# Reordered attention heads and early expert slots in a two-block transformer kernel

## The diff under test

Heads go in the order 8, 0, 9, 1, 10, 2, 11, 3, 4, 5, 6, 7, the result of a head is taken by VectorE one step later, and the differential half is squared, normalised and transposed while the last plain heads are still at work. The xv products go between the two halves' transposes. The second tile's norm factor of the expert layer no longer waits for a fourth query chunk. The first head's key scores come before the second query product, and VectorE's scaled copy of the input comes after the first two selections. The select of a head is cut in four parts between dot products. The first 8 slots (of tile 0) are not made into diagonals: VectorE multiplies their rows by the weights and adds them to the residual, which frees their buffers; slots 8 to 15 use the same eight buffers. Low parts of the query weights are put between indirect issues.

```diff
-FIRST_LO = 10
-FIRST_GATHERS = 8
-BUFFER = [s % 11 if s < 55 else (s - 44) % GATHERS for s in range(SLOTS)]
+FIRST_LO = 8
+EARLY = 8
+LO_AT = {2: 8, 4: 9, 6: 10, 8: 13, 10: 14, 12: 15, 16: 15 + RING}
+PARTS_AT = [5, 8, 11, 14]
+BUFFER = [s % 8 if s < 2 * EARLY else (s - 8) % 11 if s < 60 else (s - 49) % GATHERS for s in range(SLOTS)]
+QUERY_ORDER = [("query", 0), ("sub", 0), ("query", 1)]
+for _h in range(2, PEER_H):
+    QUERY_ORDER += [("query", _h), ("sub", _h - 1)]
+QUERY_ORDER.append(("sub", PEER_H - 1))
-MEMORY_STEPS = {("xk", 0): 2, ("xk", 1): 5, ("xk", 2): 8, ("xk", 3): 12, ("xv", 0): 16}
+HEAD_ORDER = [8, 0, 9, 1, 10, 2, 11, 3, 4, 5, 6, 7]
+MAP_ORDER = [m for unit in HEAD_ORDER for m in maps_of(unit)]
+MIX_ORDER = [2, 3, 0, 1]
+MEMORY_STEPS = {("xk", 0): 2, ("xk", 1): 5, ("xk", 2): 8, ("xk", 3): 11, ("xv", 0): 16}
...
# used_by
+            elif slot < EARLY:
+                eng.wait_ge(S("row_added"), slot + 1)
...
# TensorE
-            memory(16)
-            pe.wait_ge(S("att_normed"), 1)
-            for g in range(4):
-                turn(("mixT", g), ...)
+            for half in range(2):
+                pe.wait_ge(S("att_normed"), half + 1)
+                for g in MIX_ORDER[2 * half:2 * half + 2]:
+                    turn(("mixT", g), ...)
+                if half == 0:
+                    memory(16)
...
# ScalarE
+                if step == 11:
+                    att_square(range(8, 12), slice(512, 1024))
...
+            for kind, h in QUERY_ORDER:
+                if kind == "query":
...
+                else:
+                    sub_out(h)
+                    if h == 4:
+                        gate_exps(0)
+                        gate_exps(1)
+                    if 5 <= h < 7:
+                        for ins in weights(BATCH * (h - 5), BATCH):
+                            ins.then_inc(S("early_weights"), 1)
...
# GpSimd
+            pool.wait_ge(S("att_sums"), 1)
+            rsqrt(o_rs[:, 16:24], o_ss[:, 16:24], 1.0 / 128, S("att_rstd"))
             pool.wait_ge(S("att_sums"), 2)
             rsqrt(o_rs[:, 0:16], o_ss[:, 0:16], 1.0 / 64, S("att_rstd"))
-            rsqrt(o_rs[:, 16:24], o_ss[:, 16:24], 1.0 / 128, S("att_rstd"))
-            norm("ffn")
+            lo_parts(LAST["w_out"] + 1)
+            norm_tile("ffn", 0)
+            lo_parts(LAST["w_out"] + 3)
+            norm_tile("ffn", 1)
             lo_parts(FIRST["query"] + FIRST_LO - 1)
...
             for slot in range(SLOTS):
-                if slot == FIRST_GATHERS:
-                    lo_parts(LAST["query"] + RING)
+                if slot in LO_AT:
+                    lo_parts(FIRST["query"] + LO_AT[slot])
...
# VectorE
+            def add_row(slot):
+                dve.wait_ge(S("early_weights"), slot + 1)
...
+                v.scalar_tensor_tensor(xs[:, 0, :], rows_buf[BUFFER[slot]][:, D:2 * D], w_slot[:, slot:slot + 1],
+                                       xs[:, 0, :], ALU.mult, ALU.add).then_inc(S("row_added"), 1)
...
+            for u in range(2):
+                for part in range(4):
+                    select(u, part)
...  # then the scaled copy of the input into xn
             for u in range(UNITS):
                 for k in range(PEER_K):
-                    if k == PEER_K // 2 and u + 2 < UNITS:
-                        select(u + 2)
+                    slot = u * PEER_K + k
+                    if k in PARTS_AT and u + 2 < UNITS:
+                        select(u + 2, PARTS_AT.index(k))
...
+                    if slot == BATCH:
+                        finish_gates(0)
+                    if k == (13 if u == 0 else 3) and u + 1 < UNITS:
+                        finish_gates(u + 1)
+                    if slot in (EARLY, EARLY + BATCH):
+                        for early in range(slot - EARLY, slot - EARLY + BATCH):
+                            add_row(early)
+                    dot(slot)
```

More of the change, by code:

```diff
@@ L144, in plan @@
         if step < 12:
-            for m in maps_of(step):
+            for m in maps_of(HEAD_ORDER[step]):
                 add(("score", m))
         if 3 <= step < 15:
-            add(("pT", step - 3))
+            add(("pT", HEAD_ORDER[step - 3]))
         if step >= 4:
-            add(("pv", step - 4))
+            add(("pv", HEAD_ORDER[step - 4]))
+    for g in MIX_ORDER[:2]:
+        add(("mixT", g))
     for keys, _, _ in memory_work(16):
@@ L153, in plan @@
             add(key, chunk)
-    for g in range(4):
+    for g in MIX_ORDER[2:]:
         add(("mixT", g))
@@ L157, in plan @@
     norm("ffn")
[L158 to L162, removed]
+    for kind, h in QUERY_ORDER:
+        add((kind, h), FIRST["query"] + 2 * h + 1 if kind == "query" else None)
     for half in range(2):
@@ L258, in split_order @@
         else:
-            keys += [(name, g) for g in range(2 if name in ("reT", "sbT") else 4)]
+            keys += [(name, g) for g in (MIX_ORDER if name == "mixT" else range(2 if name in ("reT", "sbT") else 4))]
     return {key: i + 1 for i, key in enumerate(keys)}
@@ L359, in build @@
         ghead = stats(8)
-        gain_rows = A(31488, 1024)
+        gain_rows = A(7168, 1024)
         queryT = A(6144, 1024).rearrange("p (h w t) -> p h w t", h=2, w=2)
@@ L453, in used_by @@
                 eng.wait_ge(result_done, at[("y", slot // n_tile, 1)][2])
+            elif slot < EARLY:
+                eng.wait_ge(S("row_added"), slot + 1)
             else:
-                eng.wait_ge(S("slot_used"), slot - slot // n_tile + 1)
+                eng.wait_ge(S("slot_used"), slot - EARLY - slot // n_tile + 1)
         class Own:
@@ L634, in turn_probs @@
                 if u < 8:
-                    pe.wait_ge(S("exps"), u + 1)
+                    pe.wait_ge(S("exps"), MAP_ORDER.index(u) + 1)
                 else:
@@ L664, in _ @@
                 if step < 12:
-                    for m in maps_of(step):
+                    for m in maps_of(HEAD_ORDER[step]):
                         score(m)
                 if 3 <= step < 15:
-                    turn_probs(step - 3)
+                    turn_probs(HEAD_ORDER[step - 3])
                 if step >= 4:
-                    u = step - 4
+                    u = HEAD_ORDER[step - 4]
                     g, w, h = (4, 64, u) if u < 8 else (5, 128, u - 8)
@@ L673, in _ @@
                     attend(("pv", u), pT[:, u, :], [proj1[g][:, t, h * w:(h + 1) * w] for t in range(TT)], w)
-            memory(16)
-            pe.wait_ge(S("att_normed"), 1)
-            for g in range(4):
-                turn(("mixT", g), [att[:, t, k * P:(k + 1) * P] for k in (2 * g, 2 * g + 1) for t in range(TT)])
+            for half in range(2):
+                pe.wait_ge(S("att_normed"), half + 1)
+                for g in MIX_ORDER[2 * half:2 * half + 2]:
+                    turn(("mixT", g), [att[:, t, k * P:(k + 1) * P] for k in (2 * g, 2 * g + 1) for t in range(TT)])
+                if half == 0:
+                    memory(16)
             for n in range(2):
@@ L695, in sub_scores @@
                 mm.then_inc(result_done, 1)
-            for h in range(PEER_H + 1):
-                if h < PEER_H:
+            for kind, h in QUERY_ORDER:
+                if kind == "query":
                     transposed("query", h, normed("ffn") if h == 0 else None, h_1)
-                if h > 0:
-                    sub_scores(h - 1)
+                else:
+                    sub_scores(h)
             for t in range(TT):
@@ L706, in _ @@
                 n_tile = PEER_H * PEER_K
-                for i in range(n_tile):
+                first = 0 if t else EARLY
+                for i in range(first, n_tile):
                     slot = t * n_tile + i
@@ L710, in _ @@
                         natural("xv", 4, 1, h_, FIRST["xv1"] - 4)
-                    pe.wait_ge(S("diag_made"), slot + 1)
+                    pe.wait_ge(S("diag_made"), slot - EARLY + 1)
                     for half in range(2):
@@ L714, in _ @@
                                        rows_buf[BUFFER[slot]][:, D + 512 * half:D + 512 * half + 512],
-                                       start=(i == 0), stop=(i == n_tile - 1))
+                                       start=(i == first), stop=(i == n_tile - 1))
                         if i == n_tile - 1:
@@ L949, in exps @@
             def exps(m):
-                act.wait_ge(S("maxes"), m + 1)
+                act.wait_ge(S("maxes"), MAP_ORDER.index(m) + 1)
                 nc.scalar.activation(pm[:, m, 0:P], pm[:, m, 0:P], ACT.Exp, bias=nmax[:, 2 * m:2 * m + 1],
@@ L968, in memory_out, with att_square, mix_hi @@
                     park(keys, name, n)
+            def att_square(units, cols):
+                for u in units:
+                    wait_evacuated(act, ("pv", u))
+                nc.scalar.activation(xn[:, :, cols], att[:, :, cols], ACT.Square).then_inc(S("att_squares"), 1)
+            def mix_hi(g):
+                ks = (2 * g, 2 * g + 1)
```

(161 more changed lines are left out.)

## The program it belongs to

```python
# block 1, attention
a = plain_attention(mq, mk, mv)                  # 8 heads x 64
b = (softmax(s1) - lam * softmax(s2)) @ dv       # 4 heads x 128
x = x + concat(rms(a), rms(b) * 0.8) @ w_out
# block 1, experts: per token 8 heads x 16 experts = 128 slots
h = rms_norm(x, ffn_norm)
q = h @ w_query                                  # 8 heads x 2 x 128
sc = q . sub_keys                                # 8 heads x 2 x 128 keys
top 16 of each half -> 256 sums -> top 16 -> experts, gates = softmax
w = gates * gelu(h . expert_down[experts])
x = x + sum(w * expert_up[experts])              # rows of 1024
```

## Baseline

| what | value |
|---|---|
| median of three runs | 1474.99 us (1472.27 to 1475.25) |
| the profiled execution | 1471.86 us, its span 1470.1 us |
| TensorE busy | 1254.2 us (85%) |
| GpSimd busy | 904.9 us (62%) |
| VectorE busy | 801.9 us (55%) |
| ScalarE busy | 597.7 us (41%) |
| software (indirect) DMA queue | 36864 packets, 268.45 MB, 44.2% of 16 engines' span |
| low parts on GpSimd (L1175) | 226, 2578 ns each |
| indirect issues on GpSimd (L1222), first kind | 224, 1142 ns each |
| dot products on VectorE (L1492) | 224, 1264 ns each |

### Profiler output for the unedited kernel

One profiled execution on the slowest core, in us unless ns is written; L12 is line 12 of the kernel. 1 busy time (PEld: TensorE's weight loads), 2 busy tenths in 40 slices (PEclk: granted clock), 3 DMA queues, 4 the chain that ended last, 5 costly groups with the idle time before them and its releaser, 6 DMA issues.

```text
span 1470.1 us, 17338 instructions
## 1 busy us (share of the span) xinstructions
PE 1254.2 (85%) x5876; PEld 891.1 (61%) x5876; DVE 801.9 (55%) x1514; ACT 597.7 (41%) x1249; POOL 904.9 (62%) x541
## 2 busy tenths in 40 slices
PE   7798697787976887787777787999999989999997
PEld 6577587533432333333333333689999968799886
DVE  5654427467677766677777744342254452268401
ACT  5455353423431333333323322345655435555432
POOL 6972568563536544444443452396878765599985
PEclk9998798899988998888989899999999999999999
DMA  7442257799999999999999999265554744455663
GB/s 266 130 150 86 82 184 259 301 412 419 373 421 420 420 421 420 421 420 421 420 421 420 418 420 399 84 191 167 172 158 133 227 141 131 130 173 187 199 187 100
DMA packets 72942, 400.68 MB, mean 273 GB/s; under 512 B 8096, under 2 KB 8352, under 8 KB 39712
## 3 DMA queue, kind: packets, MB, share of 16 engines
q0 software_dynamic: 36864, 268.45, 44.2%
q1 hardware_dynamic: 33696, 123.35, 26.5%
q10 hardware_dynamic: 2304, 7.85, 1.5%
HBM read 396.48 MB, written 3.15 MB: 272 GB/s over the span
## 4 chain that ended last, share of the span: by engine, by line
PE 29%; issue 18%; POOL 18%; DVE 17%; DMA 15%; ACT 2%; POOLq 0%; ACTq 0%; DVEq 0%
POOL w_lo L1175 15%; DMA arena<-in_experts,arena 11%; PE bank L713 9%; PE bank L526 6%; PE bank L527 6%; PE bank L528 6%; DVE arena L1492 4%; DMA late_rows<-in_experts,arena 4%; DVE arena L1440 1%; DVE arena L1444 1%; DVE arena L1442 1%; POOL arena L1222 1%; DVE arena L1443 1%; POOL stat L1149 1%; DVE arena L1439 1%
## 5 line engine op out<-in xcount | busy, mean ns | idle before, releaser
L1175 POOL TENSOR_TENSOR w_lo<-ring,w_hi 128x1024 fp32r<-128x1024 f32 x226 | 577.2, 2578 | 171.9 <-ACT w_hi L863 171.5
L713 PE MATMUL bank<-arena,diag 128*128 128x512 f32 x896 | 438.6, 648 | 117.0 <-ACT diag L1027 116.8
L1222 POOL DMA_INDIRECT arena<-in_experts,arena x224 | 255.7, 1142 | 288.4 <-PE bank L713 234.7
L713 PEld LDWEIGHTS bank<-arena,diag 128*128 128x128 f32 x896 | 183.2, 208 | 368.2 <-issue 231.0
L1492 DVE CUSTOM_DVE_ANT_0 arena<-arena 128x1024 f32<-128x1024 f32 x224 | 277.7, 1264 | 162.3 <-DMA arena<-in_experts,arena 158.5
L863 ACT ACTIVATE w_hi<-ring 128x1024 fp32r<-128x1024 f32 x228 | 240.6, 1059 | 215.3 <-PE bank L528 164.0
L526 PE MATMUL bank<-hT_hi,w_hi 128*128 128x256 f32 x736 | 210.4, 286 | 5.0 <-DVE hT_lo L1257 2.7
L527 PE MATMUL bank<-hT_lo,w_hi 128*128 128x256 f32 x736 | 209.1, 284 | 0.0
L528 PE MATMUL bank<-hT_hi,w_lo 128*128 128x256 f32 x736 | 209.0, 284 | 0.0
L1018 ACT ACTIVATE arena<-arena 128x4 f32<-128x4 f32 (+1 forms) x66 | 13.6, 205 | 441.2 <-DVE arena L1492 441.1
L526 PEld LDWEIGHTS bank<-hT_hi,w_hi 128*128 128x128 f32 x736 | 142.1, 193 | 6.3 <-issue 5.1
(11 more groups left out here) (231 smaller groups left out, 1772.9 us busy)
## 6 DMA issues: line engine op xcount, KB each, us to landing
ring<-in_stream SPq DMA_DIRECT2D x228, 512.0 KB, 3.5
arena<-in_experts,arena POOLq DMA_INDIRECT x224, 17.3
kv_park<-arena ACTq DMA_DIRECT2D x8, 256.0 KB, 4.5
arena<-kv_park ACTq DMA_DIRECT2D x1, 2048.0 KB, 8.8
x_res<-in_x SPq DMA_DIRECT2D x2, 512.0 KB, 5.2
arena<-in_mem SPq DMA_DIRECT2D x1, 1024.0 KB, 11.4
arena<-in_sub_keys ACTq DMA_DIRECT2D x1, 1024.0 KB, 6.2
out<-arena SPq DMA_DIRECT2D x2, 512.0 KB, 2.6
```

The costliest lines, as they stand in the source:

```text
L713: mm = pe.matmul(y_banks[half][:, :], diag[:, slot % DIAGS, :], rows_buf[BUFFER[slot]][:, D + 512 * half:D + 512 * half + 512], start=(i = ...
L1175: nc.gpsimd.tensor_tensor(w_lo[:, slot, :], ring[:, slot, :], w_hi[:, slot, :].bitcast(F32), ALU.subtract).then_inc(S("lo_made"), 1)
L1222: nc.gpsimd.indirect_dma_start(out=rows_buf[b], out_offset=None, in_=experts, in_offset=bass.IndirectOffsetOnAxis(ap=expert_u[:, slot:slot ...
```

## On the chip

The edit hardly moved the run time (-0.32%).

The changed kernel takes 1468.45 us (median of seven, 1465.84 to 1471.21) against 1472.27 us for the one before on the same occasions (1470.85 to 1475.25): a ratio of 0.9968, 95% interval 0.9957 to 0.998. It is faster, but by 0.3% and not by the 1% that was forecast. The profiled execution took 1465.84 us, span 1464.0 us; it is the fastest of the seven, so differences of spans come out some 2 us larger than that of the medians.

A forecast was written before the change was run, and what follows sets the result against it. The prediction took the full indirect DMA queue (420 GB/s, about 300 to 905 us) as the bound, and summed attention 5, norm path 6, first selection 5 and cut select 1 to 17 us won: 1458 us, between 1448 and 1468.

The forecast's parts named there:

- What bounds the kernel: From about 300 to 905 us the full indirect DMA queue, at 420 GB/s, sets the time.
- Attention and its norm: Ahead of the first selection: 5 us from mixing differential with plain heads, some 6 us from a shorter norm path.
- First selection: First choice of experts, behind attention: scores first and an earlier norm factor start it and the first gather some 5 us sooner.
- These holes cost about as much as the old ones: Gaps between the first gathers, before gathers 12 and 16 in the change: about the old cost, so nothing added.
- The way to the other side: Rival: GpSimd's queue holds gather 12 for query chunks, gather 16 behind four low parts; some 15 us, chance of slower 0.04.
- The late gather 12: Part of the rival on GpSimd: gather 12 held until the last query chunks are through; some 15 us together with gather 16.
- The cut select: VectorE's select of a head, cut in parts between dot products: perhaps 1 us won.

## Looking back

### Why the prediction was wrong

The forecast was 1458 us, the time 1468.45. Direction and bound were right; one step of the sum failed, and it is worth 12 us.

**What bounds the kernel: right.** The prediction took the indirect DMA at 420 GB/s as the limit from about 300 us of the span to the end of the gathers, so that the time follows the moment at which the queue is full for good. So it is, after as before, but for one shallow hole between 360 and 400 us.

**Attention and its norm: 11 us forecast, 8.4 us measured, a size off.** The forecast was 5 us from mixing the heads and 6 us from a shorter path from the squares to the last normalised half, with the xv products fitted in for less than 1 us. The last square began 8.7 us sooner (157.80 against 166.47 us), and the path behind it took 6.9 us, where 9.5 were worked out and 16.3 had been. One term of it was the last product, put at 3.3 us as in the profile before, where it ran beside GpSimd's low parts; it took 1.23 us. So the last normalised half came 18.1 us sooner. But the xv products, which had run under the old norm chain, now held TensorE until 6.3 us after that half was ready, and the last transposes began 11.9 us sooner. Of these, 8.4 us were left when w_out ended (201.53 against 209.98 us): from its first product to its end it took 26.5 us against 23.8, with a granted clock of 0.56 in its first 7 us against 0.97. That the clock made this difference was not tested.

**First selection: 5 us forecast, 6.6 us measured.** The forecast was that the first selection of experts, with its scores made first, starts some 5 us sooner on top, and the first gather with it. It starts 13.0 us sooner (213.74 against 226.77), 4.6 us beyond w_out's gain, and the first gather is 15.0 us sooner; the other 2.0 us lie between the start of the selection and the issue. Together 16 us were forecast at the first gather and 15.0 measured.

**"These holes cost about as much as the old ones": this step failed.** The prediction put the holes between the first gathers at no change, without adding up either side. From the first gather to the dot product of slot 17 it took 73.0 us before and 84.9 us after. The main cause is the chain that frees the buffers of the first eight slots, in which VectorE adds a slot's row to the residual before its buffer can be gathered into again. Gather 8 waits for the first added row, 11.4 us at GpSimd, and gather 12 for the fifth, another 10.7 us. That fifth row stands on VectorE behind the dot product of slot 11 (282.34 us), whose rows were gathered only after the first wait, and behind 3.1 us of a cut select; VectorE comes to it at 283.48 us. Its weights, which ScalarE makes only after the seventh head's scores, came at 280.1 us, so VectorE's order ended last, by some 3 us. So a transfer, its dot product, a row and a new issue lie in series, with too few gathers in the queue to cover them; the transfers fall to 65 and 96 GB/s in two windows of 10 us.

The second wait is shown by experiment. With the weights of all eight early slots made after the sixth head's scores and the rows added together, 426 GB/s flowed where 96 had, the stretch from the first gather to slot 17 took 77.0 us, the last dot product started 7.2 us sooner, and the kernel took 1458.46 us, 10.0 us less between medians (the spans of the two profiles differ by 5.2 us only; one is of the shortest execution of its kernel, the other of the longest). With the early rows, their eight buffers and the low parts between the issues undone, and the other parts of the change kept, the stretch took 72.5 us and the kernel 1460.45 us. So the feature as built cost some 8 us against plain diagonals, and without it the holes did cost what the old ones had cost.

The first wait was left in all kernels with early rows, and its own price was not measured. The trace shows what stands ahead of its row: VectorE works without a break until it comes to it at 262.16 us, and the weights of slots 0 to 3 are made from 261.40 us, so that speeding up only one of the two would have gained less than 1 us there.

**The way to the other side named half of it.** As the strongest way to a longer time the prediction had gather 12 held on GpSimd until the last query chunks are through and gather 16 held behind four low parts, together some 15 us, which would leave 1479 us. (Its own numbers give 1458 + 15 = 1473 us.) Gather 12 was indeed late, at 285.54 us, but not for the query chunks: their last low part was through at 274.80 us, and the rest was the wait for the row. The four low parts cost next to nothing: with them moved behind gather 19 the kernel took 1466.03 us, 2.4 us less with overlapping intervals, and the transfers between 290 and 300 us ran at 400 GB/s with them and 397 without. The late gather 12 was written down as a rival and left out of the sum, though the order of issues and the row that each waits for could be read from the diff.

**The cut select: 1 us forecast; 3.4 us were won in its stretch.** The forecast was perhaps 1 us from cutting each head's select in four parts. The last dot product is 6.4 us sooner where slot 17 is 3.0 us sooner. The window 360 to 400 us moves 409 GB/s against 378. With the early rows undone 3.0 us were won there (9.5 us sooner at slot 17, 12.4 us at the last dot product), so the early rows are not the cause. That the cut select is, and not the other timing of the xv products, was not tested alone.

Sum as measured in the two profiles: 15.0 - 12.0 + 3.4 = 6.4 us at the last dot product, 6.1 us of span, 3.8 us between the medians. That the first gather came out near its forecast (16 us against 15.0) is in part luck, as attention was put too high and the first selection too low.

### What to carry to other kernels

Where a transfer queue is the bound, a step that starts it sooner pays only if the queue is then kept full: count how many transfers are issued before the first one that waits for a result, and follow that wait through every in-order engine. Releasing a buffer by a new route (here weights, row, issue) is to be compared with the old release at each slot, not in total. Work that stands ahead of an issue costs little as long as what is already queued lasts longer than it: 9.2 us of low parts behind four gathers and ring loads cost about 2 us at most, while a wait of 10.7 us, in which the queue ran dry, cost 7 us at the last dot product and 10 us between medians.

### What the runs showed of the hardware

VectorE and GpSimd hold each other up. A dot product with both inputs in on-chip memory takes 1.22 us alone; beside three of GpSimd's low parts (from 243.59 us) three took 3.4 us each, and two of those low parts took 3.4 us as well, where four in a row took 9.22 us, 2.3 us each. The dot product of slot 12 took 9.71 us, as long as four low parts in a row on GpSimd:

```profile
291.61 9.71 DVE L1539 CUSTOM_DVE_ANT_0 arena<-arena 128x1024 f32<-128x1024 f32 x1 [2.67 <-DMA arena<-in_experts,arena]
```

It ended at 301.32 us, when the low parts (291.00 to 300.22) were through. With those low parts moved away it took 1.2 us. The Trainium skill, page "SBUF — State Buffer", section "Who interferes with whom", says that a VectorE instruction with two inputs in SBUF contends with a GpSimd instruction that reads SBUF, and that the lock is exclusive; the trace agrees, 9.71 against 1.22 us, and adds that one VectorE instruction can be held up for the length of four GpSimd instructions in succession. Here this stall was hidden behind the transfers: taking it away left the last dot product where it was (917.15 against 917.04 us).
